# Two expert layers: the map from slots to tokens made on chip, stores of H ahead of two weight loads, gathers of the sum issued together

**Trace summary.** How to read it: one execution, slowest core, us unless ns; L and a number is a source line. 1 busy time by engine, 2 the same in 40 slices (tenths; PEclk the granted TensorE clock), 3 DMA queues, 4 the chain that set the end, 5 groups by cost and what they waited for, 6 DMA issues and landing times. The chain is left out here.

```text
span 2998.7 us, 27965 instructions
## 1 busy us (share of the span) xinstructions
PE 2693.0 (90%) x9664; PEld 1422.2 (47%) x9665; DVE 1005.2 (34%) x2328; ACT 649.5 (22%) x1403; POOL 265.8 (9%) x421
## 2 busy tenths in 40 slices
PE   8998798999999999987899997759997889949995
PEld 3446454444444344444564774434444447524443
DVE  1102652011366477312518322311113246231113
ACT  2211573000011100022623002301111327321110
POOL 0000120000100000000100000031111003121101
PEclk9996899999999999998999559979998989979997
DMA  4623100222144444400000003449723100048933
GB/s 166 173 74 123 33 16 3 81 84 84 56 196 168 191 173 169 186 36 29 1 1 0 1 3 123 196 162 366 270 91 117 46 1 2 1 176 317 368 128 119
DMA packets 53120, 339.62 MB, mean 113 GB/s; under 512 B 9002, under 2 KB 11932, under 8 KB 35598
## 3 DMA queue, kind: packets, MB, share of 16 engines
q1 hardware_dynamic: 32430, 274.43, 24.4%
q0 software_dynamic: 13088, 36.85, 3.5%
q10 hardware_dynamic: 7488, 26.84, 2.2%
HBM read 296.80 MB, written 40.24 MB: 112 GB/s over the span
## 5 line engine op out<-in xcount | busy, mean ns | idle before, releaser
L189 PE MATMUL banks<-H,ring 128*128 128x512 f32 (+3 forms) x1840 | 764.1, 573 | 31.9 <-ACT H L230 18.0
L189 PEld LDWEIGHTS banks<-H,ring 128*128 128x128 f32 (+1 forms) x1840 | 350.8, 191 | 436.5 <-issue 421.6
L189 PE MATMUL banks<-gate_up_w,H 128*128 x800 | 354.2, 596 | 0.0
L189 PEld LDWEIGHTS banks<-gate_up_w,H 128*128 128x128 f32 x800 | 149.5, 192 | 168.7 <-issue 168.6
L189 PE MATMUL banks<-hidden,ring 128*128 128x512 f32 x512 | 221.8, 594 | 1.6 <-PEq L358 1.6
L189 PE MATMUL banks<-down_w,hid_t 128*128 x400 | 180.0, 593 | 2.0 <-DVE hid_t L2253 2.0
L189 PEld LDWEIGHTS banks<-hidden,ring 128*128 128x128 f32 x512 | 96.9, 190 | 126.0 <-issue 126.0
L2246 DVE TENSOR_TENSOR hid<-silu_a,banks 128x256 f32<-128x256 f32 x50 | 21.1, 422 | 327.4 <-ACT silu_a L2315 228.5
L189 PE MATMUL banks<-ring,H 128*128 128x128 f32 (+3 forms) x480 | 121.2, 415 | 2.6 <-PEq L535 2.6
L423 DVE SCALAR_TENSOR_TENSOR mlp_down_scaled<-ring,silu_c,mlp_down_scaled 128x512 f32<-128x512 f32 x168 | 121.6, 766 | 3.0
L189 PEld LDWEIGHTS banks<-down_w,hid_t 128*128 128x128 f32 x400 | 76.0, 190 | 97.0 <-issue 97.0
(11 more groups left out here) (384 smaller groups left out, 3246.9 us busy)
## 6 DMA issues: line engine op xcount, KB each, us to landing
ring<-in_weights SPq DMA_DIRECT2D x70, 2048.0 KB, 10.0
gate_up_w<-in_experts SPq DMA_DIRECT2D x32, 2048.0 KB, 13.6
down_w<-in_experts SPq DMA_DIRECT2D x32, 1024.0 KB, 9.4
y_rows<-H ACTq DMA_DIRECT2D x50, 512.0 KB, 9.2
bias_tables<-bias_table SPq DMA_DIRECT2D x1, 6400.0 KB
h_rows<-rt_rows SPq DMA_DIRECT2D x10, 512.0 KB, 5.5
bias_tiles<-bias_tables SPq DMA_DIRECT2D x12, 256.0 KB, 2.9
X<-in_xT SPq DMA_DIRECT2D x4, 512.0 KB, 6.6
```

The costliest lines, as they stand in the source:

```text
L189: last = pe.matmul(out, lhsT, rhs, start=n == 0, stop=n == len(pairs) - 1)
```

**Timings so far.**

| | us |
|---|---|
| median of 3 runs (lowest to highest) | 3004.16 (3003.93 to 3006.94) |
| profiled execution, and its span | 3000.43, span 2998.7 |
| PE busy, DVE busy, ACT busy, POOL busy in the span | 2693.0, 1005.2, 649.5, 265.8 |
| mean granted TensorE clock | 0.922 |

**Computes.**

```python
def hier_moe(h, wg, bg, we, be, w_gate, w_up, w_down):
    N = h.shape[0]
    g_logits = (h @ wg + bg).astype(jnp.float32)
    g_prob = jax.nn.softmax(g_logits, axis=-1)
    g_idx = jnp.argmax(g_logits, axis=-1)
    g_weight = jnp.take_along_axis(g_prob, g_idx[:, None], axis=-1)
    e_logits = (h @ we + be).astype(jnp.float32).reshape(N, MOE_GROUPS, MOE_EXPERTS_PER_GROUP)
    e_sel = jnp.take_along_axis(e_logits, g_idx[:, None, None], axis=1)[:, 0]
    top_p, top_i = lax.top_k(jax.nn.softmax(e_sel, axis=-1), MOE_TOPK)
    top_p = top_p / jnp.sum(top_p, axis=-1, keepdims=True)
    e_weight = jnp.sum(jax.nn.one_hot(top_i, MOE_EXPERTS_PER_GROUP, dtype=jnp.float32) * top_p[..., None], axis=1)
    combine = (jax.nn.one_hot(g_idx, MOE_GROUPS, dtype=jnp.float32)[:, :, None]
               * (g_weight * e_weight)[:, None, :]).astype(h.dtype)
    out = jnp.zeros_like(h)
    for g in range(MOE_GROUPS):
        a = jnp.einsum('nd,edf->nef', h, w_gate[g])
        u = jnp.einsum('nd,edf->nef', h, w_up[g])
        hid = jax.nn.silu(a) * u * combine[:, g, :, None]
        out = out + jnp.einsum('nef,efd->nd', hid, w_down[g])
    return out
```

**Modification.** In the router, a pick takes four VectorE operations in place of eight, the number of tiles of an expert comes from a rounding (adding and taking away a large number), and their running sum from one scan. The map is built on chip: for each t and each of its two experts, one comparison makes a 128 by TILES matrix with the token's number at its tile, another a 128 by 128 matrix with a one at its row in the tile, and their product, summed over all in one bank of PSUM, is the map. The scatters, the array in HBM and the loads of the list are gone. The rows' two buffers lie in the down weights of the third expert. Only the first expert's weights are loaded ahead of the rows' stores, the second's behind them, the third's once all are stored. The tile stage issues its gathers from an unrolled list, each as soon as the rows of the tile three before it are turned. In the sum every t has its own buffers, all gathers are issued without waits, and ScalarE does the first of the two weighings.

```diff
+ROUNDER = 12582912.0
...
-        rows = sb("rt_rows", [P, 2, D])
+        tile_of = sb("rt_tile_of", [P, 2, NT])
+        row_of = sb("rt_row_of", [P, 2, NT])
+        to_tile = sb("rt_to_tile", [P, 2, NT, TILES])
+        to_row = sb("rt_to_row", [P, 2, NT, P])
+        rows = last_down.rearrange("p (s d) -> p s d", s=2)
...
-                pe.wait_ge(f["made"].sem, f["made"].value(2))
+                pe.wait_ge(f["made"].sem, f["made"].value(1))
                 pe.matmul(core.bank(1, P, 16 * NT), core.const("causal_st"),
                           both[:, :, :].rearrange("p t e -> p (t e)"), start=True, stop=True)
                 pe.matmul(core.bank(2, P, 16 * NT), core.const("ones"),
                           both[:, :, :].rearrange("p t e -> p (t e)"), start=True, stop=True)\
                     .then_inc(f["turned"].sem, 1)
+                for t in range(NT):
+                    pe.wait_ge(f["hid_ready"].sem, f["hid_ready"].value(t + 1))
+                    for z in range(2):
+                        last = pe.matmul(core.bank(0, P, TILES), to_row[:, z, t, :], to_tile[:, z, t, :],
+                                         start=t == z == 0, stop=t == NT - 1 and z == 1)
+                last.then_inc(f["hid_turned"].sem, 1)
...
                     step(dve.tensor_tensor(tmp4[:, :, :], scores, over(best, 4), ALU.is_equal))
-                    step(dve.tensor_copy(out[:, :, 0], tmp4[:, :, 0]))
-                    step(dve.tensor_copy(taken[:, :], tmp4[:, :, 0]))
-                    for e in range(1, 4):
-                        step(dve.tensor_tensor(out[:, :, e], tmp4[:, :, e], taken[:, :], ALU.is_gt))
-                        if e < 3:
-                            step(dve.tensor_tensor(taken[:, :], taken[:, :], tmp4[:, :, e], ALU.max))
-
-
-                dve.memset(no_token[:, :], 0).then_inc(f["made"].sem, 1)
+                    step(dve.tensor_tensor(tmp4[:, :, :], tmp4[:, :, :],
+                                           first_of_4[:, :, :].broadcast_to([P, NT, 4]), ALU.mult))
+                    step(dve.tensor_reduce(best4[:, :, :], tmp4[:, :, :], AX.X, ALU.max))
+                    step(dve.tensor_tensor(out, tmp4[:, :, :], over(best4[:, :, :], 4), ALU.is_equal))
...
-                step(dve.tensor_scalar(tiles[:, :], before[:, NT, :], 0.0, None, ALU.is_gt))
-                for m in range(1, NT):
-                    step(dve.scalar_tensor_tensor(out=tiles[:, :], in0=before[:, NT, :], scalar=float(P * m),
-                                                  in1=tiles[:, :], op0=ALU.is_gt, op1=ALU.add))
-
-                step(dve.tensor_copy(ends[:, 0, :], tiles[:, :]))
-                for n in range(4):
-                    a, b, d = n % 2, (n + 1) % 2, 1 << n
-                    dve.tensor_copy(ends[:, b, 0:d], ends[:, a, 0:d])
-                    step(dve.tensor_tensor(ends[:, b, d:16], ends[:, a, d:16], ends[:, a, 0:16 - d], ALU.add))
+                step(dve.tensor_scalar(tiles[:, :], before[:, NT, :], 1.0 / P, 0.5 - 0.5 / P, ALU.mult, ALU.add))
+                step(dve.tensor_scalar(tiles[:, :], tiles[:, :], ROUNDER, None, ALU.add))
+                step(dve.tensor_scalar(tiles[:, :], tiles[:, :], -ROUNDER, None, ALU.add))
+
+                step(dve.tensor_tensor_scan(out=ends[:, 0, :], data0=core.const("ones")[:, 0:16], data1=tiles[:, :],
+                                            initial=0.0, op0=ALU.mult, op1=ALU.add))
...
-                dve.tensor_copy(posu[:, :, :], pos[:, :, :]).then_inc(f["made"].sem, 1)
+                dve.wait_ge(f["numbered"].sem, f["numbered"].value(5))
+                step(dve.tensor_scalar(tile_of[:, :, :], pos[:, :, :], 1.0 / P, 0.5 / P - 0.5, ALU.mult, ALU.add))
+                step(dve.tensor_scalar(tile_of[:, :, :], tile_of[:, :, :], ROUNDER, None, ALU.add))
+                step(dve.tensor_scalar(tile_of[:, :, :], tile_of[:, :, :], -ROUNDER, None, ALU.add))
+                step(dve.scalar_tensor_tensor(out=row_of[:, :, :], in0=tile_of[:, :, :], scalar=-float(P),
+                                              in1=pos[:, :, :], op0=ALU.mult, op1=ALU.add))
+                for t in range(NT):
+                    for z in range(2):
+                        dve.tensor_scalar(to_tile[:, z, t, :], slot_no[:, 0:TILES],
+                                          tile_of[:, z, t:t + 1], core.const("token_no")[:, t:t + 1],
+                                          ALU.is_equal, ALU.mult)
+                        last = dve.tensor_scalar(to_row[:, z, t, :], slot_no[:, :], row_of[:, z, t:t + 1],
+                                                 None, ALU.is_equal)
+                    last.then_inc(f["hid_ready"].sem, 1)
+                dve.tensor_copy(posu[:, :, :], pos[:, :, :])
...
-                dve.tensor_copy(expert_end[:, :], ends[0:1, 0, :]).then_inc(f["made"].sem, 1)
+                dve.tensor_copy(expert_end[:, :], ends[0:1, 0, :])
+                dve.wait_ge(f["hid_turned"].sem, f["hid_turned"].value(1))
+                dve.tensor_copy(slot_token[:, :], core.bank(0, P, TILES))
...
             @block.sync
             def _(sp):
-                sp.wait_ge(f["made"].sem, f["made"].value(1))
-                sp.dma_start(dram["slot_token"][0:TILES * P, :].rearrange("(j p) o -> j (p o)", p=P), no_token[:, :])\
-                    .then_inc(f["stored"].sem, 16)
-                load_first(sp)
+                load_first(sp, 0)
                 for t in range(NT):
                     sp.wait_ge(f["copied"].sem, f["copied"].value(t + 1))
                     sp.dma_start(dram["h_rows"][t * P:(t + 1) * P, :], rows[:, t % 2, :])\
                         .then_inc(f[f"rows_stored{t % 2}"].sem, 16)
+                for u in range(1, U - 1):
+                    load_first(sp, u)
                 for z in range(2):
                     sp.wait_ge(f[f"rows_stored{z}"].sem, f[f"rows_stored{z}"].value(16 * (NT // 2)))
+                load_first(sp, U - 1)
 
             @block.gpsimd
             def _(pool):
-                pool.wait_ge(f["stored"].sem, f["stored"].value(16))
-                pool.wait_ge(f["made"].sem, f["made"].value(3))
-                for z in range(2):
-                    for t in range(NT):
-                        pool.indirect_dma_start(dram["slot_token"][0:TILES * P, :],
-                                                bass.IndirectOffsetOnAxis(ap=posu[:, z, t:t + 1], axis=0),
-                                                token[:, t:t + 1], None).then_inc(f["scattered"].sem, 16)
-                pool.wait_ge(f["scattered"].sem, f["scattered"].value(32 * NT))
+                pool.tensor_scalar(first_of_4[:, 0, :], core.const("tile_no")[:, 0:4], -1.0, 4.0, ALU.mult, ALU.add)                    .then_inc(f["numbered"].sem, 1)
+                for m in range(4):
+                    pool.tensor_scalar(slot_no[:, 32 * m:32 * m + 32], core.const("tile_no"), float(32 * m), None,
+                                       ALU.add).then_inc(f["numbered"].sem, 1)
...
-        def load_first(sp):
-
-            for u in range(U):
-                load_gate_up(sp, 0, u)
-                load_down(sp, 0, u)
-        route(core, l, parts, tokens, weight, posu, tile_slot, tile_ready, expert_end, load_first)
+        def load_first(sp, u):
+
+            load_gate_up(sp, 0, u)
+            load_down(sp, 0, u)
+        route(core, l, parts, tokens, weight, posu, slot_token, tile_slot, tile_ready, expert_end, load_first,
+              DN[:, (U - 1) * 2048:U * 2048])
...
-                    def load_index(i, u, n=0):
-                        k = (u + n) % U
-                        pool.dma_start(IDX[:, k:k + 1], dram["slot_token"][bass.ds(i * (U * P) + (u + n) * P, P), :])\
-                            .then_inc(f[f"idx_loaded{k}"].sem, 16)
-
-                    def gather(i, u, first=False, last=False):
-                        pool.wait_ge(f[f"idx_loaded{u}"].sem, loaded("idx_loaded", i, u))
-                        if not first:
-                            pool.wait_ge(f["rows_turned"].sem, at("rows_turned", i, u, 1 - U))
-                        if not (first and u + 1 < U):
-
-                            pool.wait_ge(f[f"gathered{(u + 1) % U}"].sem, loaded("gathered", i, u, 1 - U))
-                        if not last:
-                            load_index(i, u, 1)
+                    for n in range(TILES):
+                        u = n % U
+                        if n >= U:
+                            pool.wait_ge(f["rows_turned"].sem, f["rows_turned"].value(n - U + 1))
                         pool.indirect_dma_start(HR[:, u, :], None, dram["h_rows"][0:tokens, :],
-                                                bass.IndirectOffsetOnAxis(ap=IDX[:, u:u + 1], axis=0))\
+                                                bass.IndirectOffsetOnAxis(ap=slot_token[:, n:n + 1], axis=0))\
                             .then_inc(f[f"gathered{u}"].sem, 16)
...
-    YP = space[:, 0:4 * D].rearrange("p (s z d) -> p s z d", s=2, z=2)
```

(107 more changed lines are left out.)

5 lines of the change are left out of this document (removed).

**Outcome.** Change in run time: -1.5%.

The changed kernel takes 2960.56 us (median of 4 runs, 2957.44 to 2963.84) against 3005.55 us (4 runs) of the kernel before: ratio 0.985, 95% interval 0.9833 to 0.9867, or 45.0 us less. The profiled execution took 2959.5 us with a span of 2957.7 us, 41.0 us less than the span before. The traces so account for 41 of the 45 us: the profiled execution of the kernel before (3000.43 us) lies 5.1 us under its median, that of the changed kernel 1.1 us under its own. The forecast was 2960 us.

A forecast was written before the change was run, and what follows sets the result against it. The prediction took a serial chain in both routers, with TensorE standing still, as the bound. Gains of 24 + 11 (routers) + 6 + 5 (sums) = 46 us, less 2 for clock and chance, gave 2960 us, range 2949 to 2973 us.

The forecast's parts named there:

- 24 and 11 us in the two routers: Both routers: 28 us saved less 4 for gathers beside weights in layer 0; picks, scan and map less contention in layer 1.
- That the tile stages give nothing: Expert tiles: TensorE is the limit there and nearly never waits, so no gain is to be had.
- the way to a slower kernel: Tile stage: gathers no longer waiting for one another hold up weight loads; each of 50 tiles grows 1.1 us, 3013 us.
- The map: Routers: on-chip steps replace scatters, their wait and the index load; 23 to 9.5 us in layer 0, 10 us saved in layer 1.
- The order of stores and loads: Layer 0 router: stores of H's rows ahead of two weight loads save about 11 us; layer 1 has no counts wait to win.
- The shorter picks, rounding and scan: Routers, VectorE: fewer short operations save 2.4 us by picks and 1.7 by scan and rounding in layer 0, 3.7 in layer 1.
- the fixed deduction: Routers: 4 us taken off in layer 0, where first gathers run beside 6 MB of weights, and 3 us for contention in layer 1.
- The sums, 6 and 5 us,: Sums behind the experts: unwaited gathers and ScalarE's share leave 6.3 MB and VectorE setting the pace; 6 us layer 0, 5 us layer 1.
- Less 2 us for clock and chance: Whole kernel: 2 us taken off the 46 us total gain for clock and chance.

**Why the prediction was right in its sum and wrong in two of its steps.**

The forecast was 2960 us, from 24 and 11 us in the two routers, 6 and 5 us in the two sums, less 2 us. Measured were 2960.56 us, and by stages of the two traces 23.65, 9.86, 5.32 and 3.85 us, less 1.6 us in a stretch of the second layer that the change does not touch. So the four gains came to 42.7 us in the traces and not to 46, and the two spans differ by 41.0 us; that the medians differ by 45.0 us, one more than the forecast's 44, comes in part from a profiled execution of the kernel before that was 5.1 us faster than its median.

The routers, cut at the same events in both traces, in us ("slots known" is where VectorE has the slot of every pair of token and expert). The forecast is in brackets, and it had one number for the first two pieces of layer 1:

| piece of the router | layer 0, before and after | gained | layer 1, before and after | gained |
|---|---|---|---|---|
| logits to counts | 21.40, 8.74 | 12.66 (13.4) | 10.62, 8.54 | 2.08 |
| counts to slots known | 6.18, 4.47 | 1.71 (1.7) | 5.08, 3.78 | 1.30 (3.7 with the above) |
| slots known to the first gather's issue: the map | 22.88, 10.52 | 12.36 (13) | 17.82, 8.63 | 9.19 (10) |
| that gather, from issue to TensorE | 4.59, 7.67 | -3.08 (-4) | 4.19, 6.90 | -2.71 (-3) |

**The main cause** is the map made on chip in place of scatters, a wait and an index load through HBM: the piece that holds it shrank by 21.6 us (12.36 + 9.19) of the 33.5 us that the routers gained. With the loads put ahead of the stores again and the map left on chip, that piece still took only 10.54 and 8.77 us, and the two routers took 38.24 and 26.42 us from logits to first tile, against 55.05 and 37.71 us before. No run puts the scatters back alone; the map's share is read from where the routers are cut. TensorE stands idle at the end of each router until the first gathered rows land (33.69 us before, 11.09 us now in layer 0; 27.13 and 10.16 us in layer 1), so a shorter chain shortens the kernel, as far as the gather at its end does not get slower by it.

**That the tile stages give nothing** held: 313.66 and 313.56 us in layer 0, 267.83 and 267.78 us in layer 1. With that, the way to a slower kernel that the forecast named, tiles that grow by 1.1 us each since gathers no longer wait for one another, did not come.

**The map** was forecast to go from 23 us to 9.5 in layer 0 and measured at 22.9 down to 10.5, and at 17.8 down to 8.6 us in layer 1, with eight scatters in place of twelve.

**The order of stores and loads** was forecast to save 11 us in layer 0 and nothing in layer 1, and to slow the first gathers by 4 and 3 us, since 6 of the 9 MB of weights then move while the map is made and the first rows are gathered: 7 us won and 3 us lost. VectorE's wait for the counts fell from 11.40 to 1.10 us. With 8 of the 9 MB put ahead of the stores again in the changed kernel, layer 0 lost 6.84 us and layer 1 won 1.43 us; with the order changed alone in the kernel before, layer 0 won 9.69 us and layer 1 lost 3.57 us, where the scatters took a median of 6.4 us to land beside the weights instead of 3.9. So the order is worth 5.4 us with the map on chip, by an estimate some 7.6 us if all 9 MB went ahead (with 8 MB the waiting copy of rows came 2.2 us sooner than in the kernel before), and 6.1 us without the map. This step held in kind and about in size.

**The shorter picks, rounding and scan, 4.1 us in layer 0 and 3.7 in layer 1,** were the first step that failed: sized right as work and wrong as gain. They bring the first gather forward by 4.2 and 3.4 us, but with the old operations put back the routers grew by only 0.96 and 0.82 us: the earlier gather runs into the weights, and the later one, issued when these had nearly all moved, took 4.47 and 4.32 us. The forecast knew the collision and took a fixed 4 and 3 us off for it, but did not see that its size depends on the very terms it was taken from. When the third expert's weights were held until two gathers had landed, the gather took 4.40 and 4.33 us, and the same old operations cost 3.36 us in each layer. In layer 0 they cost less than the 4.1 us of their work because the kernel that they are compared with got its counts 0.9 us late, at a lower granted clock (0.83 against 1.00). The total came out because the fixed deduction had about the right size, not because the terms were independent.

The first gather, on GpSimd's queue, is slowed by loads on SyncE's, as the traces have it: 7.67 us beside them, 4.40 us without. The Trainium skill, in DMA: Bandwidth & Descriptors, section Issuing engines are not separate DMA queues, states that transfers started by different engines run on the same 16 DMA engines and interleave; the traces agree. By the fit in the section Anatomy of one DMA of that page of the Trainium skill, 2.0 us and the bytes at 436 GB/s, a gather of 512 KB would take an estimated 3.2 us. The trace without the weights has 4.40 us from issue to TensorE, of which 1.06 us is the issue, and the 3.3 us left agree.

**The sums, 6 and 5 us,** came at 5.32 and 3.85 us, and here the second step failed. With the old sum stage put back in the changed kernel they took 5.1 and 5.4 us longer. The forecast let the traffic of 6.3 MB pace the stage together with VectorE; in the trace of layer 0 VectorE waits for a gather only before the first two t, then for TensorE (2.21 us and 0.84 us) or not at all, while its own two operations take 1.28 and 2.15 us for each t. That the size was nearly right although the traffic does not set the pace is in part luck.

**Less 2 us for clock and chance.** The stretch of layer 1 that no code changed took 1.60 us longer (311.26 before, 312.86 after). The forecast named no cause for its 2 us, so that they fit is luck. In the six kernels of the experiments the stretch took 312.14 to 312.98 us; why the kernel before is shorter there is open.

**What to carry to other kernels.**

When TensorE idles for one small gather behind a long chain, look at every transfer through HBM in that chain first: scatters, their landing and an index load took 23 us here for 1536 numbers, and the piece with comparisons and a product on an idle TensorE in their place took 10.5. Moving bulk loads out of the way of a store moves them into the way of something else: ask which small transfer comes next on the path, and hold back what is needed last (here that made the stages shorter, 2.4 and 2.6 us; the whole time did not show it). And when a path ends in a transfer that shares its engines with bulk loads, shortening the compute ahead of it does not add up with the cost of sharing; the two have to be sized together.

**What the runs showed of the hardware that was not expected.**

- Eight scatters of 4 byte entries, 128 in each, were held up by bulk loads about as much as a gather of 512 KB (3.1 us): the wait between the issue of the last one and the next stage went from 3.34 to 6.77 us with 6 MB of weights beside them.
- The part of the program ahead of the first router, in which no experiment changes anything, ended between 1923.8 and 1931.9 us in eight traces. Differences of whole times below some 5 us mean little in this kernel even with three rounds (with the old operations put back the median was 6.3 us longer, and the changed stages of the trace were 1.8 us longer), while short pieces agree between traces to a tenth or two (the first gather without weights beside it: 4.40, 4.47, 4.47, 4.49, 4.51, 4.59 us in layer 0; the map on chip 10.52 to 10.54 us). Long stages agree less well: the tiles of layer 1 took 267.78 us in the changed kernel and 268.50 to 269.27 us in three others that have the same code there.
- The granted clock stood at 0.50 of full speed (1.2 of 2.4 GHz) from 1940 to 1960 us in the changed kernel, after gaps in TensorE's work; in the traces with the third expert's weights late and with the old sum stage it fell a little earlier, within the last transposes of rows (1.61 and 1.55 us instead of 1.09), and VectorE got its counts 0.9 and 0.8 us later.
